# FF1 six blocks further behind the mixing, W_in cast on chip, mixing of block b-2, gated weight loads

**Profiler page.** How to read it: one execution, slowest core, us unless ns; L and a number is a source line. 1 busy time by engine, 2 the same in 40 slices (tenths; PEclk the granted TensorE clock), 3 DMA queues, 4 the chain that set the end, 5 groups by cost and what they waited for, 6 DMA issues and landing times.

```text
span 2957.2 us, 57629 instructions; the slowest of 8 cores (2947.2 to 2957.2 us)
## 1 busy us (share of the span) xinstructions
PE 2675.0 (90%) x20844; PEld 1720.1 (58%) x20844; DVE 1346.5 (46%) x2404; ACT 1289.3 (44%) x2558; POOL 969.1 (33%) x665
## 2 busy tenths in 40 slices
PE   0469999999999999999999999968999999999996
PEld 0237767777776777777676777745444444444443
DVE  2335656566555656566565666521212122222222
ACT  0445656666665666666566666621101111111111
POOL 1113333333333333333333333321322333333322
PEclk6779999999999999999999999989999999999998
DMA  9623323333332333333233333466344444344331
GB/s 181 121 58 83 101 80 104 87 97 91 89 101 80 104 85 100 87 93 101 80 104 83 102 84 97 101 151 174 128 157 143 157 171 168 132 143 157 142 129 71
DMA packets 106248, 333.77 MB, mean 113 GB/s; under 512 B 11248, under 2 KB 11248, under 8 KB 95344
## 3 DMA queue, kind: packets, MB, share of 16 engines
q1 hardware_dynamic: 84512, 275.82, 27.4%
q0 software_dynamic: 21456, 54.27, 11.8%
HBM read 250.10 MB, written 134.22 MB: 130 GB/s over the span
## 4 chain that ended last, share of the span: by engine, by line
PE 75%; ACT 9%; DMA 5%; DVE 5%; issue 5%; POOL 1%; DVEq 0%; SPq 0%; ACTq 0%; POOLq 0%
PE psum L818 28%; PE psum L786 21%; PE psum L740 8%; PE psum L649 4%; PE psum L631 4%; PE psum L647 4%; DMA arena<-w_out 3%; DMA hsc<-arena 2%; PE psum L698 2%; ACT arena L789 1%; DVE arena L701 1%; ACT L704 1%; ACT arena L652 1%; PE psum L706 1%; ACT arena L653 1%
## 5 line engine op out<-in xcount | busy, mean ns | idle before, releaser
L786 PE MATMUL psum<-arena 128*128 128x256 bf16 x8192 | 1001.2, 273 | 60.9 <-ACT arena L789 58.6
L818 PE MATMUL psum<-arena 128*128 128x512 bf16 x4096 | 892.3, 380 | 23.5 <-DMA arena<-hsc 16.4
L786 PEld LDWEIGHTS psum<-arena 128*128 128x128 bf16 x8192 | 778.5, 98 | 205.9 <-issue 85.1
L818 PEld LDWEIGHTS psum<-arena 128*128 128x128 bf16 x4096 | 399.9, 98 | 512.5 <-issue 38.2
L791 POOL TENSOR_TENSOR arena<-arena 128x512 bf16<-128x512 f32 x256 | 283.8, 1109 | 683.8 <-ACT arena L789 339.3
L618 ACT ACTIVATE arena<-arena 128x1 f32<-128x1 f32 x320 | 93.0, 291 | 906.5 <-DVE arena L831 724.5
L756 POOL TENSOR_TENSOR arena<-arena 128x1024 f32<-128x1024 f32 x128 | 308.8, 2412 | 482.2 <-ACT arena L753 464.8
L789 ACT ACTIVATE arena<-psum 128x512 f32<-128x512 f32 x512 | 301.9, 590 | 187.1 <-PE psum L786 165.2
L701 DVE SCALAR_TENSOR_TENSOR arena<-psum,arena 128x512 f32<-128x512 f32 x380 | 255.7, 686 | 270.6 <-PE psum L698 132.4
L825 DVE SCALAR_TENSOR_TENSOR arena<-psum,arena 128x512 f32<-128x512 f32 x128 | 88.5, 692 | 600.4 <-PE psum L818 549.6
L838 POOL TENSOR_TENSOR arena<-arena 128x1024 f32<-128x1024 f32 x62 | 145.6, 2349 | 566.2 <-ACT arena L835 566.2
(11 more groups left out here) (86 smaller groups left out, 2262.5 us busy)
## 6 DMA issues: line engine op xcount, KB each, us to landing
hsc<-arena SPq DMA_DIRECT2D x256, 256.0 KB, 2.4
arena<-hsc SPq DMA_DIRECT2D x64, 1024.0 KB, 5.6
arena<-x SPq DMA_DIRECT2D x64, 512.0 KB, 5.0
x1s<-arena SPq DMA_DIRECT2D x64, 512.0 KB, 3.4
arena<-x1s SPq DMA_DIRECT2D x32, 1024.0 KB, 6.9
out<-arena SPq DMA_DIRECT2D x32, 1024.0 KB, 4.7
arena<-xt POOLq DMA_DIRECT2D x64, 256.0 KB, 4.7
arena<-w_ff POOLq DMA_DIRECT2D x16, 1024.0 KB, 13.5
```

The lines of the kernel that those rows point to most:

```text
L786: R.pe(lambda e, fc=fc, ph=ph, z=z: [e.matmul(ph.ap[:, z * 256:(z + 1) * 256], lhsT=w1q[fc // 4].ap[:, c, (fc % 4) * 128:(fc % 4 + 1) * 12 ...
L818: R.pe(lambda e, s_=s_, q=q: [e.matmul(ps[s_][hf].ap, lhsT=hb[fc // 16].ap[:, fc % 16, s_ * 128:(s_ + 1) * 128], rhs=w2c[fc // 4].ap[:, fc ...
```

**Starting point.**

| | us |
|---|---|
| time, median of 3 runs | 2959.14 (2958.53 to 2996.96) |
| the profiled execution's own time | 2958.78 |
| its span on the slowest core | 2957.2 |
| TensorE busy in the span | 2675.0 (90%) |
| VectorE, ScalarE, GpSimd busy | 1346.5, 1289.3, 969.1 |
| chain that ended last: TensorE, ScalarE, DMA | 75%, 9%, 5% of the span |

**Computes.**

```python
proj = jnp.einsum('bsd,de->bse', x, w_in[l])          # (B,8192,1792)
q, k, v, gu, gv = jnp.split(proj, SPLITS, axis=-1)
attn = banded_window_attention(q, k, v, sink[l])      # 8 heads, |t-s| <= 128, sink logit
gu = jax.nn.gelu(gu, approximate=False)
gv = jax.nn.gelu(gv, approximate=False)
sgu = chunked_spatial_gating(gu, gv, gmlp_ln_g[l], gmlp_ln_b[l], w_spatial[l], b_spatial[l])
mixed = jnp.concatenate([rms_norm(attn, attn_norm_g[l]), rms_norm(sgu, gmlp_norm_g[l])], axis=-1)
mix_out = jnp.einsum('bse,ed->bsd', mixed, w_out[l])
x = layer_norm(ALPHA * x + mix_out, ln1_g[l], ln1_b[l])
h = jnp.square(jax.nn.relu(jnp.einsum('bsd,df->bsf', x, w_ff1[l])))
ff_out = jnp.einsum('bsf,fd->bsd', h, w_ff2[l])
x = layer_norm(ALPHA * x + ff_out, ln2_g[l], ln2_b[l])
```

**Patch.** FF1 of a pair of blocks is recorded and placed six blocks later (LAG). W_in is read as f32 by seven plain DMAs into the space of W_ff1 and cast by VectorE and ScalarE in turns. W_ff1 comes in sixteen halves, three after the projections of each block, none before. Mixing of block b-2 is recorded between the gating of block b and the attention of block b-1; before, mixing of block b-1 came after that attention. The W_ff2 loads are placed two by two behind the inputs of the last FF1 pairs. A scratch tile is gone (the squares are written where the normalised values come later), the gating output has four buffers instead of three, and the loads of LN1's parameters come after W_out's.

```diff
@@ build_nc
+    LAG = min(6, NB // 2 - 2) // 2 * 2
+    WPF = 3
+    W2G = 2
...
-    junk = A.buf("junk", BF16, [512])
-    NSG = 3
+    NSG = 4
...
+    w1h = [Buf(w1q[k // 2].ap[:, (k % 2) * 4:(k % 2) * 4 + 4, :], f"w1h{k}") for k in range(16)]
...
+    xgate = [LT(f"xgate{i}") for i in range(NI)]
...
-    def load_w1(q, after):
-        R.dma("pool", lambda e: e.dma_start(out=w1q[q].ap.rearrange("p c n -> p (c n)"), in_=w_ff1[q]),
-              after, [w1q[q]], f"w1q{q}", 2097152)
-
-    def wload(key, dst, src, nb):
-        R.dma("pool", lambda e: e.dma_start(out=dst.ap.rearrange("p c n -> p (c n)"), in_=src), [], [dst], key, nb)
+    def load_w1(k, after):
+        q, h = divmod(k, 2)
+        R.dma("pool", lambda e: e.dma_start(out=w1h[k].ap.rearrange("p c n -> p (c n)"), in_=w_ff1[q][:, h * 2048:(h + 1) * 2048]),
+              after, [w1h[k], w1q[q]], f"w1q{k}", 1048576)
 
     x_load(0)
-    wload("wi_q", w_in_q, w_q, 2097152)
-    wload("wi_kv", w_in_kv, w_kv, 1048576)
-    wload("wi_gu", w_in_gu, w_gu, 2097152)
-    wload("wi_gv", w_in_gv, w_gv, 2097152)
     x_load(1)
-    wload("ws", wsT, ws_t, 524288)
     x_load(2)
-    for q in range(2):
-        load_w1(q, [])
...
+    stage_all = big[:, W1OFF:W1OFF + 16384]
+    nst = [0]
+
+    def wload(dst, src, n):
+        flat = dst.ap.rearrange("p c n -> p (c n)")
+        for h in range(n // 2048):
+            i = nst[0]
+            nst[0] += 1
+            sg = stage_all[:, i * 2048:(i + 1) * 2048]
+            sl = slice(h * 2048, (h + 1) * 2048)
+            R.dma("sp", lambda e, sg=sg, sl=sl: e.dma_start(out=sg, in_=src[:, sl]), [], [w1q[i]], f"wi{i}", 1048576)
+            if i % 2 == 0:
+                R.dve(lambda e, sg=sg, sl=sl: e.tensor_copy(out=flat[:, sl], in_=sg), [w1q[i]], [dst], 2048)
+            else:
+                R.act(lambda e, sg=sg, sl=sl: e.activation(out=flat[:, sl], in_=sg, func=AF.Copy), [w1q[i]], [dst], 2048)
+
+    wload(w_in_q, w_q, 4096)
+    wload(w_in_kv, w_kv, 2048)
+    small_dma("m_sk", esink, esink.ap, sink.partition_broadcast(128))
+    wload(w_in_gv, w_gv, 4096)
+    wload(w_in_gu, w_gu, 4096)
+    R.dma("pool", lambda e: e.dma_start(out=wsT.ap.rearrange("p c n -> p (c n)"), in_=ws_t), [], [wsT], "ws", 524288)
...
-    V_FRONT, V_SGU, V_ATT, V_MIX, V_FFX, V_FF = 0.0, 0.41, 0.86, 1.69, 4.43, 5.2
+    V_FRONT, V_SGU, V_ATT, V_MIX, V_FFX, V_FF = 0.0, 0.41, 0.86, 1.69, 4.43 + LAG, 5.2 + LAG
...
@@ ff1_x
-            R.dve(lambda e, dst=dst: e.tensor_copy(out=dst.ap, in_=psT.ap), [psT], [dst], 1024, 2)
+            R.dve(lambda e, dst=dst: e.tensor_copy(out=dst.ap, in_=psT.ap), [psT], [dst, xgate[i]], 1024, 2)
...
-    def load_w2(q):
+    def load_w2(q, after):
...
-              [], [w2c[q]], f"w2c{q}", 2097152)
+              after, [w2c[q]], f"w2c{q}", 2097152)
...
-    LX = 3
+    LX = 3 + LAG
     fn = 0
-    wn = 2
-    for b in range(NB + 1):
+    wn = 0
+    for b in range(NB + 2):
         if b < NB:
             front(b)
-            while wn < 8 and wn < 2 * (b + 2):
-                load_w1(wn, [gate[b]])
-                wn += 1
+            for _ in range(WPF):
+                if wn < 16:
+                    load_w1(wn, [gate[b]])
+                    wn += 1
             sgu(b)
-        if b >= 1:
+        if b >= 2:
+            mix(b - 2)
+        if 1 <= b <= NB:
             attention(b - 1)
-            mix(b - 1)
         if b >= LX and (b - LX) % 2 == 0:
             ff1_x((b - LX) // 2)
             ff1((b - LX) // 2)
             fn = (b - LX) // 2 + 1
+    small_dma("m_g2", G2, G2.ap, ln2_g.partition_broadcast(128), 524288)
+    small_dma("m_b2", B2, B2.ap, ln2_b.partition_broadcast(128), 524288)
+    w2n = 0
     for i in range(fn, NI):
         ff1_x(i)
         ff1(i)
-    small_dma("m_g2", G2, G2.ap, ln2_g.partition_broadcast(128), 524288)
-    small_dma("m_b2", B2, B2.ap, ln2_b.partition_broadcast(128), 524288)
-    for q in range(8):
-        load_w2(q)
+        R.at(2 * i + V_FFX + 0.31, 0.01, 2)
+        for _ in range(W2G):
+            if w2n < 8:
+                load_w2(w2n, [xgate[i]])
+                w2n += 1
+    for q in range(w2n, 8):
+        load_w2(q, [])
```

More of the change, by code:

```diff
@@ L545, in x_load, with small_dma @@
               [], [xt], f"xt{b % NXT}", 524288)
-    def load_w1(q, after):
-        R.dma("pool", lambda e: e.dma_start(out=w1q[q].ap.rearrange("p c n -> p (c n)"), in_=w_ff1[q]),
-              after, [w1q[q]], f"w1q{q}", 2097152)
-    def wload(key, dst, src, nb):
-        R.dma("pool", lambda e: e.dma_start(out=dst.ap.rearrange("p c n -> p (c n)"), in_=src), [], [dst], key, nb)
+    def load_w1(k, after):
+        q, h = divmod(k, 2)
+        R.dma("pool", lambda e: e.dma_start(out=w1h[k].ap.rearrange("p c n -> p (c n)"), in_=w_ff1[q][:, h * 2048:(h + 1) * 2048]),
+              after, [w1h[k], w1q[q]], f"w1q{k}", 1048576)
     x_load(0)
-    wload("wi_q", w_in_q, w_q, 2097152)
-    wload("wi_kv", w_in_kv, w_kv, 1048576)
-    wload("wi_gu", w_in_gu, w_gu, 2097152)
-    wload("wi_gv", w_in_gv, w_gv, 2097152)
     x_load(1)
-    wload("ws", wsT, ws_t, 524288)
     x_load(2)
-    for q in range(2):
-        load_w1(q, [])
+    def small_dma(key, dst, dst_ap, src, nb=4096):
+        R.dma("sp", lambda e: e.dma_start(out=dst_ap, in_=src), [], [dst], key, nb)
+    stage_all = big[:, W1OFF:W1OFF + 16384]
[18 more added lines that the diff above has]
+    R.dma("pool", lambda e: e.dma_start(out=wsT.ap.rearrange("p c n -> p (c n)"), in_=ws_t), [], [wsT], "ws", 524288)
     dd = tmpA.ap
@@ L584, in build_nc @@
                                      allow_small_or_imprecise_dtypes=True), [], [qz[i]], 512)
-    V_FRONT, V_SGU, V_ATT, V_MIX, V_FFX, V_FF = 0.0, 0.41, 0.86, 1.69, 4.43, 5.2
[L588 to L592, removed]
+    V_FRONT, V_SGU, V_ATT, V_MIX, V_FFX, V_FF = 0.0, 0.41, 0.86, 1.69, 4.43 + LAG, 5.2 + LAG
     small_dma("m_gc", gcol, gcol.ap, mix_g)
     small_dma("m_bs", bsT, bsT.ap, b_spatial)
-    small_dma("m_sk", esink, esink.ap, sink.partition_broadcast(128))
     small_dma("m_lg", LG, LG.ap, gmlp_ln_g.partition_broadcast(128), 262144)
     small_dma("m_lb", LB, LB.ap, gmlp_ln_b.partition_broadcast(128), 262144)
-    small_dma("m_g1", G1, G1.ap, ln1_g.partition_broadcast(128), 524288)
-    small_dma("m_b1", B1, B1.ap, ln1_b.partition_broadcast(128), 524288)
     R.act(lambda e: e.activation(out=esink.ap, in_=esink.ap, func=AF.Exp), [esink], [esink], 8, "el")
@@ L615, in build_nc @@
                                                     scalar2=None, op0=ALU.mult), [st, gcol], [w_out_bf[c]], 1024, 2)
+    small_dma("m_g1", G1, G1.ap, ln1_g.partition_broadcast(128), 524288)
+    small_dma("m_b1", B1, B1.ap, ln1_b.partition_broadcast(128), 524288)
     def rsqrt(src_ap, src_buf, eps_buf, scale, lnb, outb):
@@ L672, in sgu @@
         R.dve(lambda e: e.tensor_tensor(out=sf.ap, in0=sf.ap, in1=gub.ap, op=ALU.mult), [sf, gub], [sf], 512)
-        R.act(lambda e: e.activation(out=junk.ap, in_=sf.ap, func=AF.Square, accum_out=ssq_s[p].ap),
-              [sf], [junk, ssq_s[p]], 740)
+        dst = sgu_n[b % NSG]
+        R.act(lambda e: e.activation(out=dst.ap, in_=sf.ap, func=AF.Square, accum_out=ssq_s[p].ap),
+              [sf], [dst, ssq_s[p]], 740)
         rsqrt(ssq_s[p].ap, ssq_s[p], epsA, 1.0 / 512.0, lnv_s[p], rs_s[p])
-        dst = sgu_n[b % NSG]
         R.act(lambda e: e.activation(out=dst.ap, in_=sf.ap, func=AF.Identity, scale=rs_s[p].ap), [sf, rs_s[p]], [dst], 512)
@@ L720, in attention @@
                 [psO, ri], [af], 256)
-        R.act(lambda e: e.activation(out=junk.ap, in_=af.ap, func=AF.Square, accum_out=ssq_a[p].ap),
-              [af], [junk, ssq_a[p]], 740)
+        R.act(lambda e: e.activation(out=attn_n[p].ap, in_=af.ap, func=AF.Square, accum_out=ssq_a[p].ap),
+              [af], [attn_n[p], ssq_a[p]], 740)
         rsqrt(ssq_a[p].ap, ssq_a[p], epsA, 1.0 / 512.0, lnv_a[p], rs_a[p])
```

**Estimate beforehand.** The prediction took TensorE to bound the steady stage, with the change acting at its ends: 2959 us less 24 us by FF1's entry and 15 us at the end of the mixing gives 2920 us, range 2870 to 2962 us.

**After the run.** The kernel now needs 1.5% less time.

The changed kernel takes 0.985 of the time before (95% interval 0.9827 to 0.9872): 2912.95, 2913.70 and 2917.98 us, against 2958.5 to 2960.5 us. The profiled execution took 2912.95 us, its span on the slowest core is 2911.4 us.

A forecast was written before the change was run, and what follows sets the result against it.

The forecast's parts named there:

- Latency sets the blocks without FF1, because the attention is normalised late; mixing block b-2 takes that wait off: Before FF1 enters: blocks 34.6 us apart wait for the attention output's normalisation; mixing block b-2 brings them to an estimated 22 us.
- W_out lands at 73 us: At the start: without early W_ff1 loads in the way, W_out's loads end at about 73 us instead of about 92 us.
- Net 24 us gained by the time FF1 enters: At the start: FF1 enters 55 us later, at 266 us, but blocks mixed ahead save 79 us later.
- the six blocks mixed ahead: Six more blocks mixed before FF1 enters each save 28.7 - 15.6 = 13.1 us later, 79 us together.
- The end of the mixing gives back about 15 us, through gated loads under pure FF1: At the mixing's end: TensorE idles 11.5 us in 2000 to 2050; most of that and its neighbour return, about 15 us.
- The interleaved stage has little to give: In the steady stage of projections, attention, mixing and FF1: TensorE is busy 571.58 of 600 us, so little can be gained.

**Why the time was forecast nearly right, and for mostly the wrong reasons.**

The forecast was 2920 us and the changed kernel took 2913 us (0.985 of before). The sum came out by luck: it took off 24 us by the time FF1 enters, 15 us at the end of the mixing and nothing between. Measured were nothing, 34 us and 12 us. These are differences in TensorE's lost time, that is the time of a point of the run less the TensorE work issued by then, counted at its dense pitch at full clock.

**The main cause.** The gain comes from two parts: how the first weights are loaded, of which the forecast counted only W_out's earlier landing, and two small changes of buffers, which it did not count at all. With the load changes alone (W_in read plain and cast on chip, W_ff1 in halves after the first blocks, LN1's parameters after W_out) and the old buffers, the kernel took 0.9885 of before, 34 us less. With the buffers alone (no shared scratch tile, four gating buffers) it took 0.9869, 39 us less. With both it took 0.9737, 78 us less (2882 against 2960 us), so they add. The parts that the change is named after (lag of six blocks, mixing of block b-2, gated W_ff2 loads) together cost 31 us of that again: 2913 us. Taken away one at a time they do not add to 31: mixing of block b-2 cost 10 us beside the lag and 32 us without it, and the lag with its gates cost 21 us beside the old mixing and nothing beside the new.

**"Latency sets the blocks without FF1, because the attention is normalised late; mixing block b-2 takes that wait off."** The first half was read rightly: blocks 34.6 us apart became 23.9 us apart. The second half failed. With mixing of block b-1 put back, the blocks still came every 24.4 us, and the kernel was 10 us faster. The late normalisation had another cause: the squares of the gating and of the attention wrote one scratch tile, so the attention's square stood behind the gating's in ScalarE's queue, which waited 2.25 us for VectorE first. With the buffers alone changed, the normalised attention starts 2.6 us instead of 6.9 us after the operation ahead of both (the normalisation of the gating's input), TensorE waits 1.91 instead of 6.37 us for it, and the blocks come every 27 us. That this is the scratch tile and not the fourth gating buffer follows from the order of the squares; the two were not run apart. In the kernel before, ScalarE also applied LN1 (192.56 us) ahead of the copy of K (193.71 us) that the next block's attention needs; with W_ff1 moved alone the copy came first and the pitch was 30 us. That step is read from the order in the trace, and was not run by itself.

**"W_out lands at 73 us."** It left the chain at 84.3 us. With W_ff1's loads moved alone it does land at 72.6 us, so that reading of the kernel before was right; what the forecast left out is the plain read of W_in. It puts seven loads ahead of W_out on SyncE's queue, and it brings the first projections forward. The gates on W_ff1 hang on the projections of each block, and the first three blocks are now projected before W_out is there, so GpSimd issues W_ff1 into the busy stretch after all:

```profile
21.78 1.08 POOL L553 DMA_DIRECT2D arena<-w_ff  x2 [15.35 <-DVE arena L651]
34.14 0.53 POOL L553 DMA_DIRECT2D arena<-w_ff  x1 [11.27 <-DMA arena<-w_ff]
...
57.92 1.06 POOL L553 DMA_DIRECT2D arena<-w_ff  x2 [9.37 <-DVE arena L651]
```

Those are GpSimd's issues in the changed kernel. With W_in by casting DMAs and the gates as they are, the first W_ff1 load is issued at 60.0 us and W_out leaves the chain at 73.7 us; which of the two, the place in the queue or the early gates, delays W_out was not run apart. The windows from 25 to 50 us, the kernel before and then the changed one, show that the DMA engines have nothing to spare either way (last three columns: granted clock, DMA share, GB/s):

```profile
25.00:50.00 25.00, 0.00 (x0) 0.00 (x0) 4.28 (x8) 0.00 (x0) 0.00 (x0) 0.50 1.01 191
```

```profile
25.00:50.00 25.00, 7.14 (x16) 2.04 (x16) 3.15 (x3) 7.50 (x8) 1.06 (x2) 0.58 1.02 240
```

In the kernel before, one wait for W_out in the chain lasts 39.66 us (from 6.03 us), while GpSimd's queue brings W_in and early W_ff1; in the changed kernel one still lasts 35.73 us (from 17.79 us). The Trainium skill says in "DMA: Bandwidth & Descriptors", section "Issuing engines are not separate DMA queues", that DMAs started by different engines run on the same 16 DMA engines and interleave. The traces agree: the share is full in both, and moving W_ff1 alone, on GpSimd's queue, brought W_out's loads on SyncE's queue in 19 us earlier (72.6 instead of 91.7 us) and gained 25 us (0.9913 of before).

**"Net 24 us gained by the time FF1 enters."** Measured, nothing: TensorE had lost 158.7 us when FF1 entered before and 159.0 us after. The forecast let FF1 enter at 266 us and priced the six blocks mixed ahead at 13.1 us each, 79 us. FF1 entered at 280.2 us, 14 us later than forecast, and 11 us of that are W_out's landing; from there to FF1 it took 196 us, where the forecast had 193. And the work issued ahead was worth 69 us, not 79: six more blocks had been projected by then, but with the mixing a block later only five more mixed. So the loads and the buffers did make the start earlier, and the lag spent it: without lag and gates the same point has lost 104.7 us. The 54 us come back later (37 us of them at the change over to FF2), and with and without lag and gates the kernel takes 2913 and 2915 us.

**"The end of the mixing gives back about 15 us, through gated loads under pure FF1."** The right place and too small: from the 25th pair of FF1 to the end TensorE lost 38.6 instead of 72.4 us. The stretch of FF1 without mixing does it. With the gates taken away the same stretch loses 33.1 us and the kernel is 11 us faster, at 2902 us.

**"The interleaved stage has little to give."** From the 8th to the 25th pair it lost 2.0 us a block (69.6 us over 34 blocks) and needed to lose only 1.4 us (46.0 us with the buffers alone). At 571.58 of 600 us busy it looked full; summed over those 34 blocks it is the place of half of what the buffers gave. The cause there is known only in part: between 600 and 1200 us TensorE's waits fell from 27.3 to 16.1 us with the buffers alone, and ScalarE sat idle for VectorE ahead of the gating's square in 1 of 22 blocks instead of 5 of 20, but the two squares stand in the same order as before. The changed kernel keeps 9 us of that, because with the new place of the mixing TensorE waits for the normalisation of the gating's input (7.3 and 5.7 us in 600 us that the kernel before does not have); with the mixing put back the stage loses 48.3 us.

**What to carry to other kernels.**

A scratch tile that nobody reads still orders its writers: where an engine's queue runs in order, two independent chains that share one are chained, so give each its own or write into a tile that is overwritten anyway. A gate on a weight load works only if its event comes after the load that it must not disturb; here it hung on the first projections, and when these came earlier it opened early (a later gate was not tried). Price a pipeline lag by what it spends while the other stage runs alone as well as by what it gives back. When a bundle of changes moves the time little, run its parts apart, and in more than one company: here two of them gave 78 us, the others took 31 us back, and what each of those cost depended on which others were there.

**What the runs showed of the hardware.**

In this kernel TensorE's clock is part of the price of the blocks that leave it waiting. In the changed kernel the matmuls of the output projection wait for a copy before FF1 has entered, and follow FF1's matmuls without such a gap once it has. Windows over the two groups:

```profile
195.90:201.20 5.30, 5.29 (x19) 2.10 (x19) 0.78 (x2) 1.94 (x5) 0.00 (x0) 0.65 0.00 0
292.20:295.70 3.50, 3.49 (x20) 1.70 (x20) 1.88 (x3) 2.35 (x6) 0.04 (x1) 1.00 0.19 75
```

In the first the granted clock is 0.65: matmuls of 512 columns take 631 ns at the lower level (1.2 GHz), and 379 ns after it has risen to the upper one (2.4 GHz) within the group. Ahead of the group TensorE had idled 3.40 us before 189.65 us, 1.13 us before 192.05 us, and 1.32 us for the copy. In the second, with FF1's matmuls ahead, the clock is 1.00 throughout, and about as many matmuls take 3.49 instead of 5.29 us. Over 180 to 204 us, a block without FF1, the granted clock is 0.79.
